# Scores of banded and stick-breaking attention from f32r halves

## What was changed

The queries and keys of both attentions are kept as two f32r tiles each. VectorE evicts the projection to a plain f32 tile (tiles that other stages use: `qr` and `sqb`), ScalarE rounds it to the high half, VectorE subtracts to get the low half. A score block is then three f32r matmuls per head: high by high, low by high, high by low, with the two heads in turn. The stick-breaking halves lie in four tiles that all pairs share, in the room of the two `q` and two `k` tiles, and are free once the scores of the pair before are done. In the band orders one step of projections moves from after the first score step to before it.

```diff
-    "band": "caaaaccacccacccbaacccaaaaacacac",
+    "band": "acaaaccacccacccbaacccaaaaacacac",
...
-    "band7": "bbabaababbbbababbbaabaabb",
+    "band7": "abbbaababbbbababbbaabaabb",
...
+    def halves(self, name, col, raw, place, out, places, freed, ph, scale=1.0, bank="gemm"):
+
+        key = (name, col, 0)
+        return self.gemm(name, col, range(8), ("H", ph), "halves", Use(place, [("qk_lo", key)]), [("dve_ev", key)],
+                         extra=[Use(n, freed) for n in places], raw=raw, out=out, scale=scale, bank=bank)
...
+        z = [("pe_z", ("sb", p, x)) for x in range(2)]
+        return [(self.halves("w_in", 128 * p, k.qr[0][:], "qr0", k.sq, ["q0", "q1"], z, "mix", 0.125), None),
+                (self.halves("w_in", 512 + 128 * p, k.qr[1][:], "qr1", k.sk, ["k0", "k1"], z, "mix"), None),
...
+                    (self.halves("w_in_2", 4112 + 128 * p, k.sqb[0][:], "sqb0", k.bq[s], [f"bq{s}"], d, "mix2", 0.125), None),
+                    (self.halves("w_in_2", 5136 + 128 * p, k.sqb[1][:], "sqb1", k.bk[s], [f"bk{s}"], d, "mix2"), None)]
...
-            for o in two:
-                r = slice(64 * o.hh, 64 * o.hh + 64)
-                mm(sb_regions(o)[s], k.k[s2][r, blk[s]], k.q[s2][r, 128 * s:T], s != 3, False)
+            for x, y in ((0, 0), (1, 0), (0, 1)):
+                for o in two:
+                    r = slice(64 * o.hh, 64 * o.hh + 64)
+                    mm(sb_regions(o)[s], k.sk[x][r, blk[s]], k.sq[y][r, 128 * s:T], s != 3 and x == y, False)
...
+        if not fox:
+            for x, y in ((0, 0), (1, 0), (0, 1)):
+                for o in two:
+                    r = slice(64 * o.hh, 64 * o.hh + 64)
+                    i = mm(bank[2 + o.hh][:, 0:n], q[x][r, blk[b]], kk[y][r, 0:n], x == y, y == 1)
+                    if y:
+                        i.then_inc(*up("pe_s", (o.no, b)))
...
+        elif g.ev == "halves":
+            for use in g.uses[1:]:
+                free(use)
+            act.wait_ge(*at("dve_ev", g.key))
+            act.activation(a["out"][0][:], a["raw"], ACT.Copy).then_inc(*up("qk_hi", g.key))
...
+        elif g.ev == "halves":
+            for use in g.uses:
+                free(use)
+            dve.wait_ge(*at("pe_w", g.key))
+            times_r(a["raw"], o, a["scale"]).then_inc(*up("dve_ev", g.key))
+            dve.wait_ge(*at("qk_hi", g.key))
+            tt(a["out"][1][:], a["raw"], a["out"][0][:].bitcast(F32), ALU.subtract).then_inc(*up("qk_lo", g.key))
```

More of the change, by code:

```diff
@@ L59 @@
     "head8": "ababaaababaabaaaabaabaaabaababaababaab",
-    "band": "caaaaccacccacccbaacccaaaaacacac",
[L61 to L64, removed]
-    "band7": "bbabaababbbbababbbaabaabb",
+    "band": "acaaaccacccacccbaacccaaaaacacac",
+    "band3": "acaaaccaabcacccccacccaaaaacacac",
+    "band4": "acccaaaaabcacacaacaaaacccaaccaacaacc",
+    "band5": "acaaaccccacaaaaacccaaaacacbacaacacca",
+    "band6": "accaaaaaacccacaaabccacacacaacacaccaa",
+    "band7": "abbbaababbbbababbbaabaabb",
     "mem2": "abababababababaabaabbabbabaabababaabab",
@@ L134, in key @@
         return (self.name, self.col, self.ks[0]) + ((self.a["c0"],) if "c0" in self.a else ())
-SAME = {"act_small": "gs_bcol gs_g gs_ea gs_ercol gs_bgcol gs_scol gs_row ff_row sp_e sp_ln sv_p0 sv_p1 sv_p2 sv_th up_sq",
-        "dve_small": "gs_be gs_neg gs_sp gs_al gs_bl gs_er gs_bg gs_sc sp_abs ff_b ff_lf eps cx0 sv_sum sv_d sv_q sv_tl sv_11 sv_12 sv_21 sv_22",
+SAME = {"act_small": "gs_bcol gs_g gs_ea gs_ercol gs_bgcol gs_scol gs_row ff_row qk_hi sp_e sp_ln sv_p0 sv_p1 sv_p2 sv_th up_sq",
+        "dve_small": "gs_be gs_neg gs_sp gs_al gs_bl gs_er gs_bg gs_sc qk_lo sp_abs ff_b ff_lf eps cx0 sv_sum sv_d sv_q sv_tl sv_11 sv_12 sv_21 sv_22",
         "pe_small": "pe_frow pe_gcol pe_grow", "pe_s": "mp_z xa_s", "pe_pt": "mp_tr pe_xt", "pe_pv": "mp_o pe_xo",
@@ L271, in allocate_block1 @@
         m2 = len(self.open)
+        m0 = len(self.open)
+        self.sq, self.sk = ([sb(f"s{n}{x}", [128, T], F32R) for x in "hl"] for n in "qk")
+        self.close(m0)
         self.q, self.k = [sb(f"q{i}", [128, T]) for i in two], [sb(f"k{i}", [128, T]) for i in two]
@@ L325, in allocate_block2 @@
         m3 = len(self.open)
-        self.bq, self.bk = [sb(f"bq{i}", [128, T]) for i in two], [sb(f"bk{i}", [128, T]) for i in two]
+        self.bq, self.bk = ([[sb(f"b{n}{x}{i}", [128, T], F32R) for x in "hl"] for i in two] for n in "qk")
         self.bv, self.bvT = [sb(f"bv{i}", [128, 4, 128]) for i in two], sb("bvT", [128, T])
@@ L542, in first @@
         k = self.k
-        q, kk = (self.proj("w_in", c, b[0][:], Use(n, self.done2("sb", 0)), "mix", scale=s, bank=p)
-                 for c, b, n, s, p in ((0, k.q, "q0", 0.125, "b2"), (512, k.k, "k0", 1.0, "b3")))
+        z = [("pe_z", ("sb", 0, x)) for x in range(2)]
+        q, kk = (self.halves("w_in", c, k.qr[i][:], f"qr{i}", b, [n + "0", n + "1"], z, "mix", s, bank=p)
+                 for i, c, b, n, s, p in ((0, 0, k.sq, "q", 0.125, "b2"), (1, 512, k.sk, "k", 1.0, "b3")))
         v, turn = self.values("w_in", 1024, "mix", k.vT, "vT", k.v[0], Use("v0", self.done2("sb", 0)))
@@ L668, in sb_proj @@
         d = self.done2("sb", p)
-        return [(self.proj("w_in", 128 * p, k.q[s][:], Use(f"q{s}", d), "mix", scale=0.125), None),
-                (self.proj("w_in", 512 + 128 * p, k.k[s][:], Use(f"k{s}", d), "mix"), None),
+        z = [("pe_z", ("sb", p, x)) for x in range(2)]
+        return [(self.halves("w_in", 128 * p, k.qr[0][:], "qr0", k.sq, ["q0", "q1"], z, "mix", 0.125), None),
+                (self.halves("w_in", 512 + 128 * p, k.qr[1][:], "qr1", k.sk, ["k0", "k1"], z, "mix"), None),
                 self.values("w_in", 1024 + 128 * p, "mix", k.vT, "vT", k.v[s], Use(f"v{s}", d))]
@@ L1010, in proj @@
             return [self.values("w_in_2", 6160 + 128 * p, "mix2", k.bvT, "bvT", k.bv[s], Use(f"bv{s}", d)),
-                    (self.proj("w_in_2", 4112 + 128 * p, k.bq[s][:], Use(f"bq{s}", d), "mix2", scale=0.125), None),
-                    (self.proj("w_in_2", 5136 + 128 * p, k.bk[s][:], Use(f"bk{s}", d), "mix2"), None)]
+                    (self.halves("w_in_2", 4112 + 128 * p, k.sqb[0][:], "sqb0", k.bq[s], [f"bq{s}"], d, "mix2", 0.125), None),
+                    (self.halves("w_in_2", 5136 + 128 * p, k.sqb[1][:], "sqb1", k.bk[s], [f"bk{s}"], d, "mix2"), None)]
         early = {}
@@ L1384, in sb_scores @@
         p = two[0].i
-        s2 = p % 2
-        wait(("dve_ev", ("w_in", 128 * p, 0)), ("dve_ev", ("w_in", 512 + 128 * p, 0)), ("cb", 0), ("ld_cg", 0))
+        wait(("qk_lo", ("w_in", 128 * p, 0)), ("qk_lo", ("w_in", 512 + 128 * p, 0)), ("cb", 0), ("ld_cg", 0))
         for o in two:
@@ L1442, in soft_scores @@
         else:
-            wait(("dve_ev", ("w_in_2", 4112 + 128 * p, 0)), ("dve_ev", ("w_in_2", 5136 + 128 * p, 0)))
+            wait(("qk_lo", ("w_in_2", 4112 + 128 * p, 0)), ("qk_lo", ("w_in_2", 5136 + 128 * p, 0)))
         for o in two:
             free(o.uses["z", b])
[L1446 to L1450, removed]
+        if not fox:
[5 more added lines that the diff above has]
+                        i.then_inc(*up("pe_s", (o.no, b)))
         if fox:
+            for o in two:
+                r = slice(64 * o.hh, 64 * o.hh + 64)
+                i = mm(bank[2 + o.hh][:, 0:n], q[r, blk[b]], kk[r, 0:n], True, False)
             for o in two:
```

## The computation

```python
# block 1, 8 heads of width 64, queries in blocks of 128, kend = q0 + 128
z = einsum('bhtd,bhsd->bhts', q[:, :, q0:kend], k[:, :, :kend]) * 64 ** -0.5
log_rem = where(strict, log_sigmoid(-z), 0)
after = cumsum(log_rem, reverse=True) - log_rem
w = where(strict, exp(log_sigmoid(z) + after), 0)          # then w @ v
# block 2, 16 heads of width 64; a chunk of 64 sees itself and the 8 chunks before
sc = einsum("bhqd,bhkd->bhqk", qn, kb) * 64 ** -0.5 + bias
p = softmax(where(n + key_chunk_off >= 0, sc, -1e30))      # then p @ v
```

## Where the time went without the edit

| | before |
|---|---|
| time, median of 3 | 2165.04 us (2164.27 to 2165.16) |
| span of the profiled execution | 2163.6 us |
| TensorE matmul busy | 2145.8 us, 99% |
| VectorE / ScalarE / GpSimd busy | 1256.1 / 1038.3 / 469.9 us (58 / 48 / 22%) |
| the chain that ended last | 97% TensorE |
| granted TensorE clock | 9 (90% or more) in every slice |
| ScalarE rounding of a 128x512 tile to f32r | 625 ns mean |
| VectorE subtraction to a 128x512 f32r tile | 787 ns mean |

### One profiled run, no edit

One profiled execution on the slowest core, in us unless ns is written; L12 is line 12 of the kernel. 1 busy time (PEld: TensorE's weight loads), 2 busy tenths in 40 slices (PEclk: granted clock), 3 DMA queues, 4 the chain that ended last, 5 costly groups with the idle time before them and its releaser, 6 DMA issues.

```text
span 2163.6 us, 33576 instructions
## 1 busy us (share of the span) xinstructions
PE 2145.8 (99%) x12460; PEld 1765.8 (82%) x12460; DVE 1256.1 (58%) x2298; ACT 1038.3 (48%) x1950; POOL 469.9 (22%) x372
## 2 busy tenths in 40 slices
PE   9999999999999999999999999999999999999998
PEld 7777778888888888878787887777788888888887
DVE  5535664445845546666767335665556458757464
ACT  6655653333534435456657433544435445434244
POOL 2443220001201102354555550000110001101001
PEclk9999999999999999999999999999999999999999
DMA  5223212333333323322222224222234322323332
GB/s 183 79 83 96 67 54 83 97 98 98 94 97 102 100 86 108 99 74 81 62 84 65 64 83 137 84 84 78 77 93 129 112 69 93 103 88 108 97 104 92
DMA packets 107218, 199.31 MB, mean 92 GB/s; under 512 B 11800, under 2 KB 13976, under 8 KB 106800
## 3 DMA queue, kind: packets, MB, share of 16 engines
q1 hardware_dynamic: 107056, 197.16, 29.3%
HBM read 194.97 MB, written 2.15 MB: 91 GB/s over the span
## 4 chain that ended last, share of the span: by engine, by line
PE 97%; DVE 1%; ACT 1%; DMA 1%; issue 0%; SPq 0%; DVEq 0%; ACTq 0%
PE bank L1258 25%; PE bank L1264 24%; PE bank L1260 24%; PE bank L1210 20%; PE bank L1213 3%; PE bank L1279 1%; PE bank L1282 1%; PE bank L1284 1%; DMA stage<-in_wall 0%; DMA x<-in_xT 0%; DVE fout L2277 0%; DVE acc L2277 0%; SPq L2988 0%; ACT sqb L1828 0%; ACT whi L1788 0%
## 5 line engine op out<-in xcount | busy, mean ns | idle before, releaser
L1788 ACT ACTIVATE whi<-stage 128x512 fp32r<-128x512 f32 x668 | 412.9, 625 | 383.9 <-PE bank L1264 331.1
L1258 PE MATMUL bank<-hh,whi 128*128 128x512 f32 x1456 | 585.9, 402 | 0.4 <-ACT bv L1879 0.3
L1264 PE MATMUL bank<-hh,wlo 128*128 128x512 f32 x1456 | 568.7, 391 | 0.4 <-DVE wlo L2277 0.4
L1260 PE MATMUL bank<-hl,whi 128*128 128x512 f32 x1456 | 568.1, 390 | 0.4 <-DVE hl L2280 0.3
L2277 DVE TENSOR_TENSOR wlo<-stage,whi 128x512 fp32r<-128x512 f32 x492 | 378.0, 787 | 63.9 <-ACT whi L1788 59.3
L1264 PEld LDWEIGHTS bank<-hh,wlo 128*128 128x128 f32 x1456 | 273.3, 188 | 60.1 <-DVE wlo L2277 1.5
L1258 PEld LDWEIGHTS bank<-hh,whi 128*128 128x128 f32 x1456 | 273.7, 188 | 58.1 <-issue 3.7
L1260 PEld LDWEIGHTS bank<-hl,whi 128*128 128x128 f32 x1456 | 274.0, 188 | 54.6 <-DVE hl L2280 1.7
L2867 POOL TENSOR_TENSOR wlo<-stage,whi 128x512 fp32r<-128x512 f32 x176 | 239.7, 1371 | 310.1 <-ACT whi L1788 309.7
L2277 DVE TENSOR_TENSOR x<-bank,x 128x512 f32<-128x512 f32 (+1 forms) x81 | 55.5, 685 | 170.3 <-PE bank L1264 170.2
L2867 POOL TENSOR_TENSOR acc<-acc,sqb 128x512 f32<-128x512 f32 x34 | 45.7, 1345 | 278.5 <-ACT sqb L1801 278.5
(11 more groups left out here) (448 smaller groups left out, 3987.3 us busy)
## 6 DMA issues: line engine op xcount, KB each, us to landing
stage<-in_wall SPq DMA_DIRECT2D x682, 256.0 KB, 2.7
gbc<-rows SPq DMA_DIRECT2D x8, 512.0 KB, 3.9
band<-in_toep SPq DMA_DIRECT2D x16, 256.0 KB, 3.5
x<-in_xT SPq DMA_DIRECT2D x8, 256.0 KB, 5.5
fb<-rowsf SPq DMA_DIRECT2D x8, 256.0 KB, 3.7
out_y<-fout SPq DMA_DIRECT2D x8, 256.0 KB, 2.6
memx<-in_memT SPq DMA_DIRECT2D x1, 1024.0 KB, 9.2
memx<-in_mem2T SPq DMA_DIRECT2D x1, 1024.0 KB, 4.8
```

Of the source, the lines that this page charges most:

```text
L1258: pe.matmul(o, wh, hi, start=j == 0, stop=False)
L1260: pe.matmul(o, wh, lo, start=False, stop=False)
L1264: i = pe.matmul(o, wl, hi, start=False, stop=end)
L1788: act.activation(k.whi[u % NSPLIT][:], k.source(u), ACT.Copy).then_inc(*up("whi", u))
```

## Forecast, written ahead of the run

TensorE, busy 99% of the span, was taken as the bound. About 6.4 us from cheaper scores, cut to 4 to 5.5 us for weight loads, against waits of 0 to 2 us, gave 2161.5 us, between 2157 and 2167.

## Measured

Slower: a run takes 0.65% more time than it did.

The change made the kernel slower: 2178.39 us (median, 2177.48 to 2179.19) against 2164.73 us for the kernel before (2164.27 to 2165.16), a ratio of 1.0065 with a 95% interval of 1.0053 to 1.0077. That is 13.7 us more; forecast were 2161.5 us, between 2157 and 2167.

A forecast was written before the change was run, and what follows sets the result against it.

The forecast's parts named there:

- VectorE and ScalarE have room, the copies and subtractions are off the path in busy time: All pairs: 24 added ScalarE copies (0.63 us) and 24 VectorE subtractions (0.79 us) are off the path in busy time.
- Waits of 0 to 2 us: Key projection to scores, worked at the second band pair: the longer way adds small waits, 0 to 2 us in all.
- Three f32r products cost three quarters of one f32 product, since the row groups run side by side: Score blocks: one f32r product costs about a quarter of an f32 one; blocks lose 53 ns per 128 columns.
- its sum of 0.53: Score blocks of 128, 256, 384 and 512 columns: 0.53 us saved per pair, before allowing for six weight loads.
- 4 to 5.5 us saved in all: Scores of eight band and four stick-breaking pairs: 0.35 to 0.45 us saved per pair, 4 to 5.5 us in all.
- If the row groups run one after the other, 2178 us: Scores: six passes where four were, 1.1 us more per pair, kernel 13 us later; chance of slower overall 0.12.

## Looking back

### Why the prediction was wrong

**The main cause.** The loss comes from one kind of wait in the order of VectorE, in the stick-breaking stage. There the attention of one pair of heads, the running pair, is computed while the queries and keys of the next pair are projected. The subtraction that makes a low half was issued right behind the eviction, and the high half that it needs comes from ScalarE, in whose order steps of 1.3 us of the running pair stood ahead of it, in the two longest cases the four steps of its softplus. VectorE stood for 3.5 us and 2.1 us (queries and keys) while pair 0 was running and for 3.7 us (keys) in pair 1, with the running pair's own work behind the wait. TensorE then waited 0.6, 3.6 and 4.9 us for results of VectorE, 9.1 us. At pair 2 it lags by 14.6 us; the rest, 5.5 us, is found by subtraction and goes with the clock, which fell to its lower level of 1.2 GHz after each of the two long waits. With nothing but that subtraction issued one eviction later the kernel took 2164.24 us where the change took 2178.39 and the kernel before 2164.39.

**"VectorE and ScalarE have room, the copies and subtractions are off the path in busy time": this step failed.** The room was read from the span's shares (58% and 48%). It is true, and says nothing on when a queue is free: ScalarE was busy without a break from 35.2 to 40.2 us, and the copy was ordered behind that. The cost was no busy time but a wait of one engine for another one's queue, which TensorE then felt.

**"Waits of 0 to 2 us": in place of this term the stick-breaking pairs lost 14.6 us.** It was worked out for the band stage, whose orders the change adjusted, and carried over to the stick-breaking one. At the band pairs it held: TensorE waits there for 0.2 us in all (1316 to 1600 us of the kernel after), and with the change made in the band stage alone the kernel took 2164.11 us, ratio 1.0000 (0.9990 to 1.0009). The stick-breaking stage, whose orders the change left as they were, was not looked at; the trace of the kernel before showed what would stand ahead of the copy there, four softplus steps between 34.98 and 40.03 us with the eviction of the queries at 36.39.

**"Three f32r products cost three quarters of one f32 product, since the row groups run side by side": right in kind, too large in size.** Both heads' products of 512 columns follow each other in 0.23 us. The four blocks of a band pair went from 2.96 to 2.66 us and the scores of the first stick-breaking pair, up to its mask, from 2.36 to 2.11 us: 0.30 and 0.25 us a pair, where 0.35 to 0.45 were forecast. The forecast had taken 0.1 to 0.2 us a pair off its sum of 0.53 for six weight loads in place of four, a price that no row gave. In the band pairs the blocks of 128 columns took 0.07 us more each than before; that the weight loads are the reason was not tried. "TensorE: Matmul & The Clock Gate" of the Trainium skill, in its part on packing small matmuls, has matmuls in different row groups run concurrently; the trace agrees, for f32r with 64 rows each.

**"4 to 5.5 us saved in all": this failed, too.** By these blocks 8 x 0.30 + 4 x 0.25 = 3.4 us were saved, but with the long waits gone the kernel took 2164.24 us and not the 2161.5 that were forecast: no saving against 2164.39 can be told. The band stage became only 0.7 us shorter than 287.8 us, not 2.4. The new order puts a projection step between the values' products and the scores, and each change between projections and small products costs about 0.1 us: the step's first two products start 0.34 us apart, and the scores 0.33 us behind its last one, where 0.23 us is the pace. Over seven boundaries that is about 1.5 us. In the stick-breaking stage, with the subtraction issued later, the first product behind the four pairs starts at 340.54 us (340.47 before), so their 1.0 us is gone as well; short waits of 0.17, 0.43 and 0.20 us are seen there. These readings are from the traces; none was tried by itself.

**"If the row groups run one after the other, 2178 us": the right time from a mechanism that isn't there.** The measured 2178.39 us fits it to 0.4 us. Two runs deny it: with plain f32 products for the stick-breaking scores and all halves still made, the kernel took 2176.83 us, and with all f32r products and the subtraction moved, 2164.24 us. A time that fits is no proof of its reason.

**What of it was the wait, and what the work?** With VectorE rounding for itself, so that it does more and waits for nobody, the kernel took 2169.11 us: 9 of the 14 us are back. What is left there is 4.7 us by the medians. The trace shows two gaps of TensorE behind VectorE's own work, 2.75 us ahead of the first scores and 1.46 us at the values while pair 1 is running; that they are all of it was not tried.

**The clock.** After TensorE had idled for 3.55 us and for 4.93 us, the granted clock was 0.50 (52 to 56 and 88 to 94 us), and then 1.00 again; with the subtraction issued later it stayed at 1.00. "TensorE: Matmul & The Clock Gate" of the Trainium skill, in its part on the clock gate, names these two levels, 1.2 and 2.4 GHz, and idleness as what lowers the clock; the trace agrees.

### What to carry to other kernels

When an engine gets an instruction that waits for another engine, look at what that other engine has ahead in its queue at that very place, and at what stands behind the wait in the first one's queue; shares of busy time don't show either. Put the waiting half of a two-engine step some steps behind the half that feeds it: here a move of one instruction was worth 14 us, where the products that it served had won 0.25 us a pair. And check each stage in which a change acts: the band stage, whose orders were adjusted, lost nothing (2164.11 us), and the stick-breaking stage, whose orders were left alone, lost all of the 14 us.

### What the runs showed of the hardware that was not expected

- A wait of TensorE cost more than its length: 9.1 us of waits came with a lag of 14.6 us, the rest put down to the lower clock, at which the same ten products took 2.82 us where they take 1.54.
- VectorE slows beside GpSimd. The subtraction of one 128x512 tile from another took 1.52 us beside a subtraction of GpSimd and 0.69 us alone, and a copy to f32r took 1.42 us, not 0.43. The "GPSIMD Engine Reference" of the Trainium skill, in its table of the engine, lists the interfaces to SBUF as shared with VectorE, with contention for VectorE's instructions in a 2-port mode or with two SBUF inputs; the trace agrees for the subtraction, which has two. The copy has one input; whether it ran in such a mode no run here shows.
- In the band pairs three f32r products of 64 rows and 128 columns for two heads took longer (0.49 us) than one plain f32 product (0.42 us); from 256 columns on they took less (0.55 against 0.63 us).
